# A two-layer hybrid trunk with expert retrieval: weights in runs of 8 KB a partition, and expert scores that wait for their own pair of query heads

### What is the reference?

```python
x = x + concat(mixers(rms_norm(x) @ w_in)) @ w_out
x = x + memory_xattn(rms_norm(x), rms_norm(mem), wq, wk, wv, wo)    # 4 heads of 64
# expert retrieval, on h = rms_norm(x)
q = (h @ w_query).reshape(..., 8, 2, 64)                 # 8 heads, two halves
s = einsum("bthpd,hpnd->bthpn", q, sub_keys)             # 128 keys per half
s1, i1 = top_k(s[..., 0, :], 16); s2, i2 = top_k(s[..., 1, :], 16)
cand = s1[..., :, None] + s2[..., None, :]               # 256 candidates
cidx = i1[..., :, None] * 128 + i2[..., None, :]
top, pos = top_k(cand, 16); eidx = take_along_axis(cidx, pos)
act = gelu(einsum("bthkd,btd->bthk", u_tab[eidx], h))
y = einsum("bthk,bthkd->btd", softmax(top) * act, v_tab[eidx])
```

### Which lines change?

The order in DRAM of `w_out`, the four cross attention matrices and the query weights is changed in `layouts`, on the host, so that what a partition gets of one chunk lies in one run of 8 KB; each load then reads one run for each partition, into the same place. In `select`, TensorE's wait for all four copies of the queries is replaced by a wait for one pair of heads ahead of the first head of each pair.

```diff
@@ select, tensor
         p = Steps(S, "pe", pe)
         yield p.begin()
-        yield M.issued("act", ("query", 3), S.phase)
-        pe.wait_ge(M.act_done, M.mark("act", ("query", 3), S.phase))
         yield K.load_near((S.phase, "subkeys"))
         pe.wait_ge(K.sk_in, 16 * (2 * l + half + 1))
         for n, (c, hd) in enumerate(STEPS):
+            if c == 0 and hd % 2 == 0:
+                yield M.issued("act", ("query", hd // 2), S.phase)
+                pe.wait_ge(M.act_done, M.mark("act", ("query", hd // 2), S.phase))
             if n:
                 yield S.issued("act", ("copied", n - 1))
@@ loads, start
         elif kind in ("out", "query"):
-            src = flat("w_out" if kind == "out" else "peer_wq", l).rearrange("(k p) n -> p k n", p=P)[:, :, n * 256:(n + 1) * 256]
-            sp.dma_start(K.chunk(c, ND, 256), src).then_inc(K.ring[s], 16)
-        elif kind == "wo":
-            sp.dma_start(K.chunk(c, 2, D), flat("xattn_wo", l).rearrange("(k p) n -> p k n", p=P)).then_inc(K.ring[s], 16)
+            src = flat("w_out" if kind == "out" else "peer_wq", l)[:, n * ND * 256:(n + 1) * ND * 256]
+            sp.dma_start(K.chunk(c, ND * 256), src).then_inc(K.ring[s], 16)
         else:
-            sp.dma_start(K.chunk(c, ND, 256), flat("xattn_" + kind, l).rearrange("(k p) n -> p k n", p=P)).then_inc(K.ring[s], 16)
+            sp.dma_start(K.chunk(c, ND * 256), flat("xattn_" + kind, l)).then_inc(K.ring[s], 16)
@@ layouts (on the host)
+    def by_rows(v, n):
+
+        k = v.shape[1] // P
+        return np.ascontiguousarray(v.reshape(L, k, P, -1, n).transpose(0, 2, 3, 1, 4).reshape(L, P, -1))
+
...
-            "w_in": np.ascontiguousarray(packed), "w_out": a["w_out"], "xattn_wq": a["xattn_wq"], "xattn_wk": a["xattn_wk"],
-            "xattn_wv": a["xattn_wv"], "xattn_wo": a["xattn_wo"], "peer_wq": a["peer_w_query"], "sub_keys": sub_keys,
+            "w_in": np.ascontiguousarray(packed), "w_out": by_rows(a["w_out"], 256),
+            "xattn_wq": by_rows(a["xattn_wq"], 256), "xattn_wk": by_rows(a["xattn_wk"], 256),
+            "xattn_wv": by_rows(a["xattn_wv"], 256), "xattn_wo": by_rows(a["xattn_wo"], D), "peer_wq": by_rows(a["peer_w_query"], 256), "sub_keys": sub_keys,
```

### Where does the old version spend its time?

How to read it: one execution, slowest core, us unless ns; L and a number is a source line. 1 busy time by engine, 2 the same in 40 slices (tenths; PEclk the granted TensorE clock), 3 DMA queues, 4 the chain that set the end, 5 groups by cost and what they waited for, 6 DMA issues and landing times.

```text
span 3616.2 us, 38712 instructions
## 1 busy us (share of the span) xinstructions
PE 3120.5 (86%) x10776; PEld 1760.7 (49%) x10776; DVE 2536.9 (70%) x6594; ACT 1134.6 (31%) x3683; POOL 2304.2 (64%) x2052
## 2 busy tenths in 40 slices
PE   7666779889899979989899979979989978787777
PEld 6465556446355536636455536635645533233322
DVE  3354179988975499896855599897884567777744
ACT  2221223333333333343323233333332322322222
POOL 0000046776777776676787766676777767777776
PEclk9777799999999989999999989999999999989999
DMA  4102179999999999998999999998999989999999
GB/s 166 35 12 96 62 279 387 332 338 331 332 361 402 385 357 393 360 360 300 326 387 404 401 334 385 363 347 305 350 338 400 394 331 404 406 403 409 395 408 367
DMA packets 347957, 1188.01 MB, mean 329 GB/s; under 512 B 34528, under 2 KB 75488, under 8 KB 341984
## 3 DMA queue, kind: packets, MB, share of 16 engines
q0 software_dynamic: 294912, 1073.87, 78.3%
q1 hardware_dynamic: 52832, 111.67, 8.6%
HBM read 1183.31 MB, written 2.10 MB: 328 GB/s over the span
## 4 chain that ended last, share of the span: by engine, by line
PE 21%; POOL 10%; DVE 8%; DMA 6%; issue 5%; ACT 2%; DVEq 0%; ACTq 0%
PE ps L2202 6%; PE ps L2198 6%; DMA arena<-in_peer_u,arena 6%; POOL arena L2100 5%; POOL arena L2092 5%; DVE arena L2120 3%; PE ps L1843 2%; PE ps L400 1%; PE ps L404 1%; DMA arena<-in_peer_v,arena 1%; PE ps L1607 0%; PE ps L1745 0%; DVE arena L786 0%; PE ps L1224 0%; ACT arena L309 0%
## 5 line engine op out<-in xcount | busy, mean ns | idle before, releaser
L2092 POOL DMA_INDIRECT arena<-in_peer_u,arena x1024 | 1142.2, 1115 | 833.6 <-DVE arena L1951 488.4
L2120 DVE SCALAR_TENSOR_TENSOR arena<-arena 128x1024 f32<-128x1024 f32 x1024 | 1252.4, 1224 | 492.3 <-DMA arena<-in_peer_u,arena 440.7
L2100 POOL DMA_INDIRECT arena<-in_peer_v,arena x1024 | 1161.9, 1135 | 463.8 <-PE ps L2202 239.9
L2198 PE MATMUL ps<-arena 128*128 128x512 f32 x2048 | 1122.3, 631 | 244.9 <-ACT arena L2183 183.9
L2202 PE MATMUL ps<-arena 128*128 128x512 f32 x2048 | 1092.1, 616 | 1.7 <-DVE arena L902 1.7
L2198 PEld LDWEIGHTS ps<-arena 128*128 128x128 f32 x2048 | 373.6, 197 | 635.3 <-issue 311.6
L2202 PEld LDWEIGHTS ps<-arena 128*128 128x128 f32 x2048 | 390.6, 196 | 344.3 <-issue 323.9
L2183 ACT ACTIVATE arena<-arena 128x128 f32<-128x128 f32 x1024 | 390.6, 392 | 347.2 <-DVE arena L2148 245.3
L2171 ACT ACTIVATE arena<-arena 128x4 f32<-128x4 f32 x256 | 75.7, 296 | 699.7 <-DVE arena L2142 695.0
L400 PE MATMUL ps<-arena 128*128 128x256 f32 x896 | 235.1, 391 | 2.9 <-DVE arena L340 1.8
L400 PEld LDWEIGHTS ps<-arena 128*128 128x128 f32 x896 | 172.3, 195 | 101.3 <-issue 82.8
(11 more groups left out here) (351 smaller groups left out, 3309.5 us busy)
## 6 DMA issues: line engine op xcount, KB each, us to landing
arena<-in_w_in SPq DMA_DIRECT2D x36, 1024.0 KB, 8.3
arena<-in_w_out SPq DMA_DIRECT2D x16, 1024.0 KB, 16.5
arena<-in_peer_wq SPq DMA_DIRECT2D x16, 1024.0 KB, 16.5
arena<-in_peer_u,arena POOLq DMA_INDIRECT x1024, 6.6
arena<-in_peer_v,arena POOLq DMA_INDIRECT x1024, 6.6
arena<-in_w_in SPq DMA_DIRECT2D x8, 848.0 KB, 10.9
arena<-in_w_in SPq DMA_DIRECT2D x4, 1120.0 KB, 7.8
arena<-in_w_in SPq DMA_DIRECT2D x4, 1040.0 KB, 6.7
```

The costliest lines, as they stand in the source:

```text
L2092: pool.indirect_dma_start(u[:, g % RING_U, :], None, K.dram["peer_u"], bass.IndirectOffsetOnAxis(idx[:, (g // TILE) % 2, g % TILE:g % TILE ...
L2100: pool.indirect_dma_start(v[:, g % RING_V, :], None, K.dram["peer_v"], bass.IndirectOffsetOnAxis(idx[:, (g // TILE) % 2, g % TILE:g % TILE ...
L2120: nc.vector.scalar_tensor_tensor(u[:, s % RING_U, :], u[:, s % RING_U, :], 1.0, hb[:, (s // TILE) % 2, :], ALU.mult, ALU.mult, accum_out=d ...
L2198: nc.tensor.matmul(K.ps[:, 0, :], diag[:, g % RING_DIAG, :], v[:, g % RING_V, 0:512], start=(g % TILE == 0), stop=(g % TILE == TILE - 1), ...
```

### How long did it take before?

| | before |
|---|---|
| median of 3 runs | 3620.78 us (3616.75 to 3625.55) |
| profiled execution, its own time | 3617.48 us |
| profiled execution, span | 3616.2 us |
| mean granted TensorE clock | 0.946 |
| TensorE matmul busy | 3120.5 us (86%) |
| VectorE busy | 2536.9 us (70%) |
| GpSimd busy | 2304.2 us (64%) |
| gathers' DMA queue, share of 16 engines | 78.3% |
| weights' DMA queue, share of 16 engines | 8.6% |
| GpSimd's longest wait, for the first indices | 476.8 us |
| longest wait of `peer_u` gathers for indices between 2900 and 3600 us | 8.6 us |

### What happened to the run time?

The edit saved 1.2% of the run time.

| | before | after |
|---|---|---|
| median | 3623.16 us (3616.75 to 3637.75, 4 runs) | 3580.86 us (3575.07 to 3585.99, 4 runs) |
| ratio after to before, 95% interval | | 0.9877 (0.9842 to 0.9912) |
| profiled execution, its own time / span | 3617.48 / 3616.2 us | 3585.99 / 3584.7 us |
| mean granted TensorE clock | 0.946 | 0.947 |
| TensorE / VectorE busy | 3120.5 / 2536.9 us | 3119.7 / 2544.6 us |

The kernel became 1.2% faster, 42 us by the medians. The engines do the same work; what changed is when it is done. The profiled execution of the kernel after is the slowest of its four, so differences between the two profiles come out smaller than those between the medians. The timeline of the kernel after shows the start of the experts, as the earlier trace rows does for before: the first copy of the queries, the first score, the first gather.

What follows compares the result with a forecast made beforehand. The experts' gathers, with DMA engines full or TensorE close to full, were taken to set the time: 3621 - 19 (start) + 2 (scores) - 8 (loads), about 3596 us; half the tile 6 wait gives 3592 us, range 3570 to 3613.

Steps and rivals of the forecast that it cites:

- three gains: Earlier start of the gathers, 19 us; cheaper weight loads, 8 us; half of an 8.6 us wait for indices at tile 6.
- The start: Ahead of the first gather: the first score needs only the first query copy, so gathers start earlier; 19 us, less 2.
- The 2 us taken off: At the start, where TensorE does the queries alone: scores now cut into the queries, a loss of 2 us.
- Later tiles are almost never short of indices.: Expert tiles after the start: indices are nearly always ready, so all 19 us of the earlier start reach the end.
- the seventh tile alone: Tile 6 of the experts: its 8.6 us wait for first indices may vanish; half of it takes 3596 to 3592 us.
- The loads: 29 weight chunks after the first gather, in 1 KB pieces before: long runs save about 19 us at most, 8 counted.
- The way to the other side: 8 KB runs hold DMA engines, scores delay later queries' matmuls: 10 us in each of four phases, 3640 us; slower 0.08.

Runs made afterwards that it cites:

- run 25: Not a label of a run: the text says that the gathers "run 25 us earlier", where "run" is a verb and 25 us the time.

### Why was the prediction right, and which terms were off?

The forecast was 3592 us in a range of 3570 to 3613; the measured 3580.86 us lies inside, and more runs of the same kernel gave a ratio of 0.9876 (0.9862 to 0.9890), 45 us less than before against 29 forecast. The cause was forecast rightly in kind; each of its three gains was sized too small, and one step of the reasoning missed.

The main cause is the order of the work, not the loads. With the weights loaded as before and the scores waiting pair by pair, the kernel took 3586.11 us, ratio 0.9906 (0.9892 to 0.9921), 34 of the 45 us. With the new layout and the old wait, it took 3615.10 us, ratio 0.9991 (0.9982 to 1.0001). With both, but the old wait in the first phase alone, it took 3609.51 us, ratio 0.9974 (0.9960 to 0.9989), so about 36 of the 45 us go when the first gather starts late again: its early start is the largest part.

- **The start, counted as 17 us net.** The step was right: the first score needs only the first copy, and everything behind it moves forward. It was too small. The score moved by 19.7 us as reckoned, but the first gather by 24.7 (477.2 to 452.5), because the first choice of experts no longer shares VectorE with the norm ahead of the next mixer stage; score to gather shrank from 17.1 to 12.1 us. The prediction held that stretch fixed. The 2 us taken off for scores that cut into the queries were too few for the queries themselves, whose last copy in the first phase came 13 us later (472.3 against 459.3 us); but that of the second phase came earlier than before all the same (1259.4 against 1262.1 us).
- **"Later tiles are almost never short of indices."** This step missed. It was true of the kernel before, not of one whose gathers run 25 us earlier. With the new order in the first phase alone, GpSimd's later waits for indices rose from 11.6 to 23.3 us, one of 15.5 us at the third tile among them, and the gain was 22 us (ratio 0.9938, 0.9924 to 0.9953). With the new order in the later phases too, these waits are gone and the kernel is another 12 us faster; the prediction gave those phases 4, for the seventh tile alone. How much of the 12 is the waits isn't shown, as the weave places all other instructions anew as well: the last copy of the fourth phase's queries comes 53 us earlier than before (2855.0 against 2908.4 us).
- **The loads, counted as 8 us.** They bring about 11 (0.9906 to 0.9876) with the new order and about 3 without it; both intervals are wide beside such numbers. The reason given holds: the DMA engines are full where these chunks are loaded, and a piece of 1 KB takes more of their time than its share of the bytes. In one stretch of 140 us the weights' queue took 11.9% of the engines for 6.82 MB in runs of 8 KB, 2.4 us per MB, and 13.1% for 6.54 MB in pieces of 1 KB, 2.8 us per MB. For 29 chunks of 1.05 MB this makes an estimate of 11 us. The prediction started from 3.2 and 2.5 us per MB and took their difference as 0.65 (it is 0.7), which gave 19 us; it then counted only 8 of them. With pieces of 512 B and the same order, the kernel took 3604.15 us, 27 us above the whole change. The time of the weights' own packets doesn't account for that, as it was 2.8 us per MB there too; the gathers' packets took longer beside them (2.56 against 2.51 us per MB). The Trainium skill, "DMA: Bandwidth & Descriptors", section Specifications, puts the smallest transfer at full rate at 512 B. The trace does not bear that out for these loads beside gathers: pieces of exactly 512 B took the sum of both from 410 to about 357 GB/s while a chunk was under way, and pieces of 1 KB to about 394.
- **The way to the other side** was that long runs hold the DMA engines against the gathers and that scores hold up the queries, at 3640 us. Neither showed as a cost: from 2680 to 2800 us the rate beside loads was 410 GB/s with runs of 8 KB against 403 with pieces of 1 KB in the same order, and the last copies of the queries came earlier than before in every phase but the first (1259.4, 2036.6 and 2855.0 against 1262.1, 2068.2 and 2908.4 us).

That the layout is worth more with the new order than alone (11 against 3 us) isn't clear of noise: if the two only added, the ratio of both would be 0.9897 against the measured 0.9876, and the three intervals leave about that much open. Nor is there an explanation. With the layout alone GpSimd still waits 8.6 us for indices at the seventh tile, so a lead won ahead of it could be lost there, but that kernel's lead over the kernel before was 4.7 us at the end of the fourth tile and already gone at the end of the fifth. No run takes that apart.

### What carries over to other kernels?

Where a queue of gathers sets the end, look for the first instruction that feeds it, and make it wait for its own operands and not for a whole stage; then check every later hand-over of the same kind, since the earlier start makes waits of what used to arrive just in time. A load that nobody waits for still costs where the DMA engines are full: here runs of 8 KB for each partition were better than pieces of 1 KB, and these better than pieces of 512 B. Moving one piece of work out from under another stage can shorten the chain itself, so measure to the first gather, not to the first score.

### What did the runs show of the hardware?

Pieces of 512 B cost more than their number suggested: twice as many pieces as with 1 KB raised the loss against runs of 8 KB from about 9 to 27 us (3586.11 and 3604.15 against 3576.73 us), although the record counts fewer packets (31840 against 52832) and landing was shorter (13.2 against 16.7 us for a query chunk). The number of packets and the landing time do not rank these loads; the bytes moved over the whole stretches with loads do (315.5, 311.2 and 305.7 MB in the same 815 us with 8 KB, 1 KB and 512 B). A short window can mislead: from 1880 to 2000 us the three kernels show 401, 402 and 399 GB/s. The share of DMA time hides the difference as well: from 2680 to 2800 us it reads 1.03 in all three kernels at 410, 403 and 394 GB/s.
